# Latent attention: the causal corner as eight more contraction rows, and a filler tile behind the first scores

**Profile.** How to read it: one execution, slowest core, us unless ns; L and a number is a source line. 1 busy time by engine, 2 the same in 40 slices (tenths; PEclk the granted TensorE clock), 3 DMA queues, 4 the chain that set the end, 5 groups by cost and what they waited for, 6 DMA issues and landing times. The chain is left out here.

```text
span 3439.5 us, 35301 instructions
## 1 busy us (share of the span) xinstructions
PE 2974.0 (86%) x13448; PEld 2400.5 (70%) x13448; DVE 1580.6 (46%) x1931; ACT 1234.6 (36%) x2003; POOL 710.0 (21%) x317
## 2 busy tenths in 40 slices
PE   6999998777778769889898999694985999998998
PEld 5787886656667557667677678582775877787786
DVE  3666652356763237787777766514222220111121
ACT  3555542334531235455544555423113110111110
POOL 2111121100012112332233323212211212121111
PEclk8999999988999879999999999897998999999999
DMA  4112122132233112121211222241420111111112
GB/s 109 43 44 62 56 74 64 21 62 44 51 110 135 55 65 63 44 62 51 63 39 56 63 63 74 104 129 55 146 93 18 49 37 49 43 49 43 43 43 74
DMA packets 239268, 218.87 MB, mean 64 GB/s; under 512 B 29304, under 2 KB 200856, under 8 KB 239128
## 3 DMA queue, kind: packets, MB, share of 16 engines
q1 hardware_dynamic: 238096, 215.41, 20.6%
q10 hardware_dynamic: 1032, 1.57, 0.3%
HBM read 156.66 MB, written 41.42 MB: 58 GB/s over the span
## 5 line engine op out<-in xcount | busy, mean ns | idle before, releaser
L179 POOL TENSOR_TENSOR w_lo<-w_raw,w_hi 128x1024 fp32r<-128x1024 f32 (+3 forms) x228 | 535.2, 2349 | 2124.8 <-ACT w_hi L171 2124.8
L171 ACT ACTIVATE w_hi<-w_raw 128x1024 fp32r<-128x1024 f32 (+3 forms) x228 | 224.1, 986 | 787.6 <-PE u_y_ps L1763 222.3
L2386 DVE SCALAR_TENSOR_TENSOR d_acc<-d_padded,vectors,d_acc 128x1024 f32<-128x1024 f32 x240 | 397.3, 1655 | 4.5
L197 PE MATMUL d_pp<-h_hi,w_hi 128*128 128x512 f32 x896 | 367.7, 410 | 12.3 <-PEq L67 5.2
L197 PE MATMUL d_pp<-h_hi,w_lo 128*128 128x512 f32 x896 | 368.3, 411 | 0.0
L197 PE MATMUL d_pp<-h_lo,w_hi 128*128 128x512 f32 x896 | 365.3, 408 | 0.0
L197 PE MATMUL s_pp<-h_hi,w_hi 128*128 128x512 f32 x512 | 206.8, 404 | 11.9 <-PEq L67 11.9
L197 PEld LDWEIGHTS d_pp<-h_hi,w_hi 128*128 128x128 f32 x896 | 174.6, 195 | 56.3 <-issue 18.0
L2170 POOL TENSOR_TENSOR d_probs<-d_probs 128x128 f32<-128x128 f32 (+3 forms) x64 | 123.5, 1929 | 410.7 <-ACT d_probs L2284 410.6
L197 PE MATMUL s_pp<-h_hi,w_lo 128*128 128x512 f32 x512 | 205.4, 401 | 0.0
L197 PE MATMUL s_pp<-h_lo,w_hi 128*128 128x512 f32 x512 | 204.6, 400 | 0.0
(11 more groups left out here) (333 smaller groups left out, 6511.3 us busy)
## 6 DMA issues: line engine op xcount, KB each, us to landing
w_raw<-in_w_in SPq DMA_DIRECT2D x97, 512.0 KB, 4.0
w_raw<-in_w_gate_up SPq DMA_DIRECT2D x44, 512.0 KB, 3.9
w_raw<-in_w_down SPq DMA_DIRECT2D x22, 512.0 KB, 3.7
gates<-s_gate SPq DMA_DIRECT2D x16, 512.0 KB, 5.2
f_gate<-gates SPq DMA_DIRECT2D x16, 512.0 KB, 5.2
w_raw<-in_w_out SPq DMA_DIRECT2D x16, 512.0 KB, 3.8
w_raw<-in_w_proj SPq DMA_DIRECT2D x16, 512.0 KB, 4.7
x_tok_in<-in_x SPq DMA_DIRECT2D x8, 512.0 KB, 7.4
```

The lines of the kernel that those rows point to most:

```text
L171: act.activation(self.hi[:, s, 0:chunks, :], self.raw[:, s, 0:chunks, :], ACT.Copy).then_inc(self.rounded[s], 1)
L179: pool.tensor_tensor(self.lo[:, s, 0:chunks, :], self.raw[:, s, 0:chunks, :], f32(self.hi[:, s, 0:chunks, :]), ALU.subtract).then_inc(self ...
L197: mm = pe.matmul(halves(ps)[h], w[:, k, :], x[:, k, h * HALF:(h + 1) * HALF], start=(k == 0 and r == 0), stop=(k == chunks - 1 and r == 2))
L2386: dve.scalar_tensor_tensor(out=acc[:, :], in0=x, scalar=wt, in1=acc[:, :], op0=ALU.mult, op1=ALU.add).then_inc(c["taps"], 1)
```

**Starting point.**

| what | value |
|---|---|
| median of three runs | 3442.72 us |
| profiled execution, its own time | 3441.59 us |
| its span in the trace | 3439.5 us |
| TensorE / VectorE / ScalarE / GpSimd busy, of the span | 86% / 46% / 36% / 21% |
| latent attention in the span | about 687 to 975 us |
| score matmul of 512 columns over 96 rows, median | 389 ns |
| projection matmul of 512 columns over 128 rows, median | 389 ns |
| masking memset, 64 x 64, x64 | 112 ns each |
| reduction to the maximum, x64 | 290 / 758 / 1226 ns (least / median / most) |

**Computes.**

```python
CHUNK = 64
Q_BLOCK = 128
def chunk_causal_softmax_attention(q, k, v):
    scale = q.shape[-1] ** -0.5
    key_chunk = jnp.arange(seq_len) // CHUNK
    def block(args):
        q_blk, i = args
        q_chunk = (i * Q_BLOCK + jnp.arange(Q_BLOCK)) // CHUNK
        allowed = key_chunk[None, :] <= q_chunk[:, None]
        z = jnp.einsum("bhqd,bshd->bhqs", q_blk, k).astype(jnp.float32) * scale
        p = jax.nn.softmax(jnp.where(allowed, z, -jnp.inf), axis=-1)
        return jnp.einsum("bhqs,bshd->bhqd", p.astype(v.dtype), v)
```

**Modification.** The masked corner is no longer written over the scores. The per-head tiles of q and k get eight more rows (96 to 103), one for each block of 128 tokens. In q's rounded part row b is 1 for the first 64 tokens of block b and 0 elsewhere; in k's rounded part it is -1e30 for the last 64 tokens of block b and 0 elsewhere; in both remainders these rows are 0. VectorE fills them once, ahead of its first tile, and the first score waits for it. The memset and its semaphore leave `top`. In `when` the halves of filler tile 5 go from steps -1 and 1 to 1 and 2, those of tile 6 from 2 and 3 to 3 and 4; the rounding of the weights of tiles 7 and 8 comes one step later.

```diff
+    ALL = QK + QB
...
-        q_hi = mem.sb("m_q_hi", [QK, 2, TOK], F32R)
-        q_lo = mem.sb("m_q_lo", [QK, 2, TOK], F32R)
+        q_hi = mem.sb("m_q_hi", [ALL, 2, TOK], F32R)
+        q_lo = mem.sb("m_q_lo", [ALL, 2, TOK], F32R)
...
-        when = {5: (-1, 1), 6: (2, 3), 7: (8, 9), 8: (18, 19), 9: (20, 21), 10: (22, 23), 11: (24, 25), 12: (26, 27),
+        when = {5: (1, 2), 6: (3, 4), 7: (8, 9), 8: (18, 19), 9: (20, 21), 10: (22, 23), 11: (24, 25), 12: (26, 27),
                 13: (33, 34), 14: (36, 37), 15: (41, 42)}
-        round_at = {7: 2, 8: 5, 9: 11, 10: 20, 11: 22, 12: 24, 13: 29, 14: 34, 15: 38}
+        round_at = {7: 3, 8: 6, 9: 11, 10: 20, 11: 22, 12: 24, 13: 29, 14: 34, 15: 38}
...
             def top(u):
                 n = (u % QB + 1) * P
-                z = sc[u % 2]
                 dve.wait_ge(c["scored"], u + 1)
-                dve.memset(z[0:ROWS, n - ROWS:n], MASKED).then_inc(c["masked"], 1)
-                dve.wait_ge(c["masked"], u + 1)
-                dve.tensor_reduce(stats[:, u % 3, 1:2], z[:, 0:n], AX.X, ALU.max, negate=True).then_inc(c["maxed"], 1)
+                dve.tensor_reduce(stats[:, u % 3, 1:2], sc[u % 2][:, 0:n], AX.X, ALU.max, negate=True).then_inc(c["maxed"], 1)
...
+            def blocked(x, half):
+                y = x[QK:ALL].rearrange("r a (b f i) -> r a b f i", b=QB, f=2)
+                return [y[:, a, :, half, :] for a in range(2)]
+
+            def set_masks():
+                own_block = ident[QK:ALL, QK:ALL].unsqueeze(2).to_broadcast([QB, QB, ROWS])
+                for x in (q_hi, q_lo, k_hi, k_lo):
+                    dve.memset(f32(x[QK:ALL]), 0.0).then_inc(c["masks_zero"], 1)
+                dve.wait_ge(c["masks_zero"], 4)
+                for a in range(2):
+                    for x, half, value in ((q_hi, 0, 1.0), (k_hi, 1, MASKED)):
+                        dve.tensor_scalar(blocked(x, half)[a], own_block, value, None, ALU.mult).then_inc(c["masks_set"], 1)
+
+            set_masks()
             for t in range(EARLY):
...
+                if u == 0:
+                    pe.wait_ge(c["masks_set"], 4)
...
-                k = [m.sb(f"k_{x}", [QK, 2, TOK], F32R) for x in ("hi", "lo")]
+                k = [m.sb(f"k_{x}", [QK + QB, 2, TOK], F32R) for x in ("hi", "lo")]
```

More of the change, by code:

```diff
@@ L992, in latent_attention @@
         o_ps = mem.ps("m_o_ps", [P, 2 * P])
-        names = """n_round n_low k_round k_low taken_v turned_x turned_y r_sum r_round r_low scored masked maxed prob inverse
+        names = """n_round n_low k_round k_low taken_v turned_x turned_y r_sum r_round r_low scored masks_zero masks_set maxed prob inverse
             normed turned t_round t_low pv o_copied o_done gate_mul""".split()
```

**After the run.** The edit hardly moved the run time (-0.4%).

The changed kernel takes 3429.90 us, median of five runs (3428.04 to 3434.34), against 3442.72 us: 12.8 us less. The ratio is 0.996 with an interval of 0.9947 to 0.9973, that is 9 to 18 us. The prediction was 3434.2 us with a range of 3430 to 3439 us, so the time lies 0.1 us outside the range, on the faster side.

What follows compares the result with a forecast made beforehand. The prediction took VectorE to lead the latent attention's loop, with no engine full. From 3442.7 us it took 7 for the memset and 2.5 for the filler and added 1 for the set-up: 3434.2 us, range 3430 to 3439.

Steps and rivals of the forecast that it cites:

- What bounds the loop: Latent attention's loop of 64 units: no engine full, VectorE leads (busy 99.7 of 125 us in its second half), units chained through it.
- The memset's term: In each of the loop's 64 units, 0.15 us from memset to reduction, 9.6 us in all; about three quarters, 7 us, gained.
- The moved filler: At the loop's start, units 0 and 1 get through ScalarE's 10.79 us wait for the second head's copies; 2.5 us gained.
- The wider contraction: Score matmuls growing from 96 to 104 rows are free: 512 columns take 389 ns with 96 and with 128 rows.
- The set-up of the mask rows: Four memsets and four products on VectorE from 687 us on, 8 to 13 us in all; about 1 us shows.
- The rival: Set-up on eight partitions at half rate, over 25 us, delays first tiles and copies some 13 us: 3446 us; slower: 0.05.

**Why the direction was right and the range too narrow.**

The main cause of the gain is that VectorE no longer does one memset of 64 x 64 and a wait for it in each of the 64 units. Masking by contraction rows alone, with the fillers where they were, took 3431.64 us against 3442.69 us; the change with the memset put back took 3438.87 us; the kernel before with a second memset took 3453.52 us. By the medians each 64 memsets are worth 7 to 11 us. How this cost splits between VectorE's own time and TensorE's clock is estimated below and was not isolated.

**What bounds the loop: right.** The prediction said that VectorE leads the loop and that each unit passes through it. The run that moved the memset behind the normalising, onto a spare tile, makes this sharper: it took 3441.94 us, beside 3431.54 us for the change and 3442.34 us for the kernel before. VectorE's time in the unit counts at either of the two places, and not only the delay between scores and softmax.

**The memset's term: mis-sized, 7 us predicted, about 10 measured.** The prediction took 9.6 us of memset and wait (64 times 0.15 us) and let three quarters through. That share was the step that failed, with a term that was left out beside it. The direct part was less than three quarters: between units 32 and 46 the changed kernel gains 0.087 us a unit, with a granted clock of 0.97 in both traces, and where a filler stands in every step, units 18 to 24, it gains 0.05 us; over 64 units I estimate 3 to 6 us from these two paces.

What the prediction left out is TensorE's clock. The mean granted clock is 0.9286 with the memset twice, 0.9305 to 0.9323 in the four kernels that have one in each unit, and 0.9345 to 0.9348 without it. As there are two levels, 1.2 and 2.4 GHz, 0.9307 means 13.9% of the span at the lower one and 0.9346 means 13.1%: an estimated 28 us less at half rate.

Single executions tell something of how the gain splits, because the time of an execution goes with its clock: of the kernel before, the shortest (3430.03 us) was granted 0.935 and the longest (3449.37 us) 0.928. Only in the series with the memset twice do the two not go together. Taken at the same reading, the kernels lie closer together than their medians do. At 0.933 six executions of the kernel before average 3436.4 us, and six without the memset (the change, its repeat and the mask rows alone) 3434.7 us; at 0.934 two and six average 3434.5 and 3432.0 us; at 0.935 four and three average 3432.8 and 3429.5 us. That leaves an estimated 2 to 3 us for the direct part, at or below the low end of the paces, and 7 to 8 of the 10 us that go with the clock; by the paces it is 4 to 7 us. Neither number isolates the two: the readings are rounded to 0.001, and only 12 of 52 executions of the kernel before reached 0.933.

Where the clock is won is shown only in part. In the attention stage, 714 to 968 us, it reads 0.91 to 0.92 in the three traces without the memset, 0.89 to 0.91 in the four with one and 0.87 with two. One hundredth of these 254 us is an estimated 5 us at the lower rate, so the stage holds the smaller part of the 28 us. Where the rest falls these traces cannot show: up to 687 us they all read 0.95 to 0.96, from 975 us on 0.93, and the profiled executions of the kernel before and of the changed one were both granted 0.933 over the whole span. That less VectorE time keeps TensorE at the higher clock because it stands idle less is an inference. The Trainium skill names such a mechanism (TensorE: Matmul & The Clock Gate, "What's actually happening": the clock has two rates, set by how busy TensorE has been lately). The order of the stage's clocks by the number of memsets agrees with it, but TensorE's busy time in the stage does not follow that order: 189.5 to 193.5 us without the memset, 188.4 to 193.8 us with one.

**The moved filler: wrong, 2.5 us predicted, none measured.** The prediction saw that ScalarE waited 10.79 us for the second head's copies and counted on the first two units passing through the gap. They did, 7.0 us earlier. But the fillers are the same work in the same loop: the lead was 2.3 us at units 3 and 4 and 0 at unit 5, behind the step where the last of the moved halves now stands. With only the filler moved the kernel took 3442.32 us, the time of before. The failed step is taking a lead at the start of the loop for a gain at its end; the 2.5 us had no working behind them.

**The wider contraction: right.** The prediction took it to be free. The median score matmul of a remainder takes 389 ns over 104 rows as over 96, all widths together.

**The set-up of the mask rows: right that it would be nearly hidden, 1 us predicted, none seen.** It took 9.7 us, inside the estimate of 8 to 13 us, and VectorE had taken the first tile (697.14 us, 0.69 us long before the change) by the time TensorE used its bank again at 697.98 us. The rival, a set-up at half that rate that takes over 25 us and pushes back the first tiles, did not come up.

**The sum.** 7 + 2.5 - 1 = 8.5 us was predicted and 12.8 us measured; 10.8 us by the repeat of the change, which took 3431.54 us against 3442.34 us. Two errors partly cancelled: the memset's term was about 3 us too small and the filler's 2.5 us too large, so the sum came nearer than its terms did, by luck. The range allowed nothing for a second effect of the same sign and ended at 3430; the median came at 3429.90. Single executions of one kernel spread far more than the missing 0.1 us: 3430.0 to 3449.4 us before the change.

**What to carry to other kernels.**

In a loop where several engines take turns, look for the small operations that the leading engine repeats in every unit: 0.15 us, 64 times, was worth about 10 us here. Only a part of that came directly, an estimated 2 to 6 us; the rest went with a higher granted clock of TensorE, so the clock has to be a term of the estimate. Work that is constant over the loop, as a mask, can ride in spare contraction rows of a matmul; here that cost nothing that could be measured, with the rows written once in a gap. A lead won by reordering is only a gain if the work behind the reordered item was not in the loop anyway: follow it unit by unit to where it is used up, before you book it.

**What the runs showed of the hardware that was not expected.**

- Memsets in a row start further apart than their rows are long. Each of the four set-up memsets of 2048 elements a row reads 1.76 us, but they start 2.14 us apart (687.45, 689.59) with nothing but "issue" between them. The Trainium skill's rule of one cycle for each element (VectorE: DVE Perf Modes, "Zero memsets can be issued as uint32 (trn2)") gives an estimated 2.13 us at the page's 0.96 GHz, which agrees with the spacing and not with the row. Yet the first product, which waits for all four, starts 1.80 us behind the start of the last memset (693.87, 695.67), so the last one is done when its row ends. The products of 512 elements on eight rows read 0.42 us and start 0.33 to 0.35 us apart.
- The same kernel's executions differ by up to 19 us, and their times go with the mean granted clock of TensorE (0.935 at 3430 us, 0.928 at 3449 us). The traces of the kernel before and of the one with only the filler moved differ by 7.0 us of span, while their medians differ by 0.4 us. A single pair of traces shows mechanisms, and not a size of this order.
